# A first projection on scaled but not yet normalised inputs, with the norm and the shift put on its sums

**Profile.** One profiled execution on the slowest core, in us unless ns is written; L12 is line 12 of the kernel. 1 busy time (PEld: TensorE's weight loads), 2 busy tenths in 40 slices (PEclk: granted clock), 3 DMA queues, 4 the chain that ended last, 5 costly groups with the idle time before them and its releaser, 6 DMA issues.

```text
span 407.3 us, 7089 instructions; the slowest of 8 cores (402.6 to 407.3 us)
## 1 busy us (share of the span) xinstructions
PE 382.1 (94%) x2796; PEld 334.8 (82%) x2796; DVE 272.6 (67%) x540; ACT 182.5 (45%) x360; POOL 73.3 (18%) x67
## 2 busy tenths in 40 slices
PE   8979999999999599989998998989999999999992
PEld 6556777788879468989997998979999999998991
DVE  2689998986769966351587763466676676553554
ACT  3564457667931025374442344245433333334334
POOL 4500005452320198300072200000000000000000
PEclk9899999999999859995999999998888888888886
DMA  8998990062501403789889687999999999980001
GB/s 214 316 313 228 290 306 4 2 206 76 183 2 51 156 1 96 216 258 342 277 256 326 216 293 252 295 340 339 314 329 325 339 345 334 311 301 1 2 1 51
DMA packets 24851, 86.64 MB, mean 213 GB/s; under 512 B 2897, under 2 KB 4081, under 8 KB 24818
## 3 DMA queue, kind: packets, MB, share of 16 engines
q1 hardware_dynamic: 22658, 78.32, 59.4%
q10 hardware_dynamic: 2160, 7.87, 6.1%
HBM read 85.64 MB, written 0.54 MB: 212 GB/s over the span
## 4 chain that ended last, share of the span: by engine, by line
PE 70%; DVE 16%; DMA 6%; ACT 3%; issue 3%; SPq 1%; DVEq 0%; ACTq 0%
PE ps L1840 23%; PE ps L1447 6%; PE ps L1448 6%; PE ps L1451 6%; PE ps L1658 5%; PE ps L1724 4%; DMA x_t<-x_in 3%; DMA ada_late<-ada_in 3%; DVE inv_lanes L1238 3%; DVE sub_tmp L1234 3%; DVE ada_early L1046 2%; PE ps L1580 2%; PE ps L1526 2%; DVE x_t L1100 2%; PE ps L1706 2%
## 5 line engine op out<-in xcount | busy, mean ns | idle before, releaser
L1840 PEld LDWEIGHTS ps<-h,ring 128*128 128x128 f32 x704 | 96.5, 218 | 4.3 <-issue 1.7
L1840 PE MATMUL ps<-h,ring 128*128 128x130 f32 x704 | 97.6, 304 | 0.9 <-DVE h L1345 0.9
L1658 PE MATMUL ps<-h_ext,rest_raw 128*128 128x130 f32 (+2 forms) x320 | 42.9, 287 | 0.0
L1658 PEld LDWEIGHTS ps<-h_ext,rest_raw 128*128 128x128 f32 x320 | 40.3, 199 | 0.4
L1046 DVE SCALAR_TENSOR_TENSOR ada_late<-ada_late,c_act 128x1024 f32<-128x1024 f32 x24 | 31.0, 1300 | 4.5 <-DMA ada_late<-ada_in 4.5
L1359 DVE SCALAR_TENSOR_TENSOR cu<-ps,col,cu 128x128 f32<-128x128 f32 x44 | 15.4, 351 | 25.6 <-ACT cu L746 24.8
L1364 DVE TENSOR_TENSOR down_lo<-ring,down_hi 128x1024 fp32r<-128x1024 f32 x22 | 26.9, 1223 | 8.2 <-ACT down_hi L1010 8.2
L1447 PE MATMUL ps<-h_hi,wv_hi 128*128 128x512 f32 x64 | 26.9, 420 | 0.0
L1448 PE MATMUL ps<-h_lo,wv_hi 128*128 128x512 f32 x64 | 25.9, 405 | 0.0
L1451 PE MATMUL ps<-h_hi,wv_lo 128*128 128x512 f32 x64 | 25.9, 405 | 0.0
L746 ACT ACTIVATE cu<-ps,col 128x128 f32<-128x128 f32 x22 | 8.1, 367 | 37.2 <-PE ps L1840 37.2
(11 more groups left out here) (293 smaller groups left out, 761.2 us busy)
## 6 DMA issues: line engine op xcount, KB each, us to landing
ring<-wbig_in SPq DMA_DIRECT2D x74, 512.0 KB, 10.2
ada_late<-ada_in SPq DMA_DIRECT2D x24, 512.0 KB, 7.5
ada_early<-ada_in SPq DMA_DIRECT2D x16, 512.0 KB, 6.1
rest_raw<-wrest_in ACTq DMA_DIRECT2D x15, 512.0 KB, 6.8
x_t<-x_in SPq DMA_DIRECT2D x8, 512.0 KB, 9.6
ada_gate<-ada_in SPq DMA_DIRECT2D x8, 512.0 KB, 7.3
rest_raw<-wrest_in SPq DMA_DIRECT2D x5, 512.0 KB, 5.8
wv_raw<-wv_in SPq DMA_DIRECT2D x4, 512.0 KB, 8.8
```

The source lines that it names most:

```text
L1658: mm = pe.matmul(bank(rest_bank(i))[:, lo:EXT], rest_raw[REST_SLOT[i]][:, k, :], h_ext[:, k, lo:EXT], start=(k == 0), stop=(k == KT - 1))
L1840: mm = pe.matmul(dst[:, 0:OUT], w[:, k, :], h2[:, k, :], start=(k == 0), stop=(k == KT - 1))
```

**Old kernel.**

| what | value |
|---|---|
| time, median of 3 runs | 408.22 us (407.94 to 410.33) |
| the profiled execution's own time | 409.07 us |
| its span, slowest core | 407.3 us (402.6 to 407.3 over the cores) |
| TensorE busy | 382.1 us (94%) |
| VectorE busy | 272.6 us (67%) |
| ScalarE busy | 182.5 us (45%) |
| GpSimd busy | 73.3 us (18%) |
| mean granted TensorE clock, slowest core | 0.904 |
| HBM read | 85.64 MB |

**Task.**

```python
c_act = jax.nn.silu(c)
mod = (c_act @ ada_w[i] + ada_b[i])[:, None, :]            # 1024 -> 6 * 1024
sh1, sc1, gt1, sh2, sc2, gt2 = jnp.split(mod, N_MOD, axis=-1)
h = rmsnorm(x, norm1_w[i]) * (1.0 + sc1) + sh1
p = h @ w_in[i]
a_b, a_c, a_x, qkv, z, beta_logit, alpha = jnp.split(p, cut, axis=-1)
...
qkv = jax.nn.silu(causal_dwconv(qkv, conv_qkv_w[i]))       # width 4, zero ahead of the sequence
q, k, v = jnp.split(qkv.reshape(b, l, 3 * DN_HEADS, DN_HEAD_DIM), 3, axis=2)
beta = jax.nn.sigmoid(beta_logit)
g = -jnp.exp(a_log[i]) * jax.nn.softplus(alpha + dt_bias[i])
o = gated_delta_rule(l2norm(q), l2norm(k), v, g, beta)     # chunks, each with a triangular solve
```

**Change tried.** The loop of the key projection no longer waits for the norm. `h_hi` and `h_lo` are now the two parts of `x * scale1` alone. rstd is a factor of each position, so VectorE multiplies each finished PSUM tile of keys and values by it (`norm_keys`, `norm_values`, 1,024 elements each). The shift's share is a constant of each output channel: 96 small matmuls on quarters of the array (`shift_rows`) make it from `shift1` and the raw weights, it becomes a bias of the SiLU, and a small correction (`edge`) takes the missing taps off the first three positions. The squares of x are taken by ScalarE and summed by VectorE in the loop, and one pair of matmuls sums them over partitions at its end. The 8 scale sums come first, one to a tile; the 8 shift sums come after the loop. c is loaded and broadcast first, and x, key weights and scale rows are loaded tile by tile together. The beta/alpha rows leave the loop: 16 float32 matmuls on quarters after it. The value heads are placed later in TensorE's order: head 0 is spread over the key statistics and products, heads 1 and 2 come after the inversion's input has been sent. The normalisation and convolution of value head 0 stand within the inversion's steps. The low parts of the value weights stay on GpSimd, in another order. Ring slots and buffers are moved to fit.

```diff
+ADA_FIRST = [SC1 + k for k in range(KT)] + [SH1 + k for k in range(KT)]
...
 (sync)
+            sp.dma_start(c_row[0:1, :], c).then_inc(s.c_in, 16)
+            sp.dma_start(col[:, :], cols).then_inc(s.cols_in, 16)
             load_wk(0)
+            load_ada(0)
+            load_x(0)
+            for k in range(1, KT):
+                load_x(k)
+                if k >= ADA_SLOTS:
+                    sp.wait_ge(s.ada_dve, k - ADA_SLOTS + 1)
+                load_wk(k)
+                load_ada(k)
...
 (scalar)
+            for k in range(KT):
+                ada_arrived(act, k)
                 if k >= 4:
                     act.wait_ge(s.wk_used, k - 3)
+                act.activation(wk_hi[:, k % 4, :], wk_raw[:, k, :], ACT.Copy).then_inc(s.wk_hi, 1)
+                act.wait_ge(s.ada_dve, k + 1)
+                act.wait_ge(s.mod_base, 2)
+                act.activation(scale1[:, k:k + 1], ...).then_inc(s.mod1, 1)
+                act.wait_ge(s.mod1, k + 1)
+                act.wait_ge(s.x_in[k], 16)
+                for part in h_parts(k):
+                    act.activation(h_hi[:, k, part], x_t[:, k, part], ACT.Copy, scale=scale1[:, k:k + 1]).then_inc(s.h_hi, 1)
+                if k >= 4:
+                    act.wait_ge(s.x_add, k - 3)
+                act.activation(acc[:, :] if k == 0 else x_square[(k - 1) % 3][:, :], x_t[:, k, :],
+                               ACT.Square).then_inc(s.x_sq, 1)
...
 (vector)
+            def square_sum(k):
+                dve.wait_ge(s.x_sq, k + 1)
+                if k > 1:
+                    dve.wait_ge(s.x_add, k - 1)
+                dve.tensor_tensor(acc[:, :], acc[:, :], x_square[(k - 1) % 3][:, :], ALU.add).then_inc(s.x_add, 1)
...
+            ada_sum(0)
+            wk_low(0)
             for k in range(KT):
-                dve.wait_ge(s.mod1, 2 * k + 1)
-                for n, part in enumerate(h_parts(k)):
-                    dve.scalar_tensor_tensor(out=x_t[:, k, part], in0=x_t[:, k, part], scalar=scale1[:, k:k + 1],
-                                             in1=sq[0][:, part], op0=ALU.mult, op1=ALU.mult).then_inc(s.xn, 1)
+                if k + 1 < KT:
+                    ada_sum(k + 1)
+                h_low(k)
                 if k + 1 < KT:
                     wk_low(k + 1)
-                for i in range(2 * k + ADA_AHEAD, min(2 * k + ADA_AHEAD + 2, ADA_DVE)):
-                    ada_sum(i)
-                h_low(k)
+                    square_sum(k + 1)
...
+            def norm_keys(i):
+                dve.wait_ge(s.k_mm, i + 1)
+                dve.wait_ge(s.x_rs, 4)
+                dve.tensor_tensor(bank(2 * i, 2), bank(2 * i, 2), rs[:, :], ALU.mult).then_inc(s.scaled, 1)
+            def norm_values(j):
+                dve.wait_ge(s.v_mm, j + 1)
+                dve.tensor_tensor(bank(V_BANK[j], 2), bank(V_BANK[j], 2), rs[:, :], ALU.mult).then_inc(s.scaled, 1)
...
+            for i in range(8, 10):
+                ada_sum(i)
+            norm_keys(0)
+            norm_keys(1)
+            last_low()
+            dve.wait_ge(s.ba_mm, 4)
+            (ba_rows, two halves)
+            for i in range(10, ADA_DVE):
+                ada_sum(i)
+            (shift1; ba_terms)
+            k_conv(0, (1,))
+            (gates)
+            k_conv(0, (2, 3))
+            norm_keys(2)
+            (gates)
+            k_conv(1)
+            k_conv(2)
+            dve.wait_ge(s.kv_rows, 1)
+            (kv_shift; k_edges 0, 1, 2)
+            norm_keys(3)
+            k_conv(3)
+            k_edges(3)
+            coefficients(0)
+            system(0)
+            system(1)
+            coefficients(1)
+            system(2)
+            system(3)
...
 (inversion, step j)
+                if j == V0_NORM_AT:
+                    norm_values(0)
+                if j == V0_CONV_AT:
+                    v_conv(0)
+                    v_edges(0)
...
 (tensor)
             for k in range(KT):
                 if k == 0:
-                    pe.wait_ge(s.x_ln, 2)
-                    pe.wait_ge(s.ba_lo, 1)
+                    pe.wait_ge(s.c_ready, 2)
                 for half in range(2):
-                    pe.matmul(bank(6 + half)[0:4 * NH, :], ba_split[:, k, :], h_hi[:, k, halves[half]], ...)
...
+                if k == KT - 1:
+                    pe.wait_ge(s.x_add, KT - 1)
+                    for half in range(2):
+                        pe.matmul(bank(6 + half), ones[:, :], acc[:, half * BANK:(half + 1) * BANK],
+                                  start=True, stop=True).then_inc(s.x_stat, 1)
...
+            def shift_rows():
+                pe.wait_ge(s.k_conv, 3)
+                pe.wait_ge(s.wv_in, 16 * NH)
+                for at, count, weights in ((0, KF, ...wk_raw), (KF, 1, ...wk_last_raw), (NH, NH, ...wv_raw)):
+                    for k in range(KT):
+                        for q in range(NB):
+                            mm = pe.matmul(bank(1)[quarter(q), at * SUB:(at + count) * SUB]...,
+                                           shift1[:, k:k + 1].to_broadcast([P, SUB]), weights(k)[:, :, quarter(q)],
+                                           start=(k == 0), stop=(k == KT - 1))
+                mm.then_inc(s.kv_rows, 1)
...
             pe.wait_ge(s.wk_last_lo, 1)
-            half_tile(6, wk_last_hi, wk_last_lo, 1)
+            half_tile(6, wk_last_hi, wk_last_lo, 1, 0, 5)
+            fold()
+            half_tile(6, wk_last_hi, wk_last_lo, 1, 5, 7)
+            ba_shift_mm()
+            half_tile(6, wk_last_hi, wk_last_lo, 1, 7, KT)
+            pe.wait_ge(s.gate_dve, 3)
+            half_tile(6, wk_last_hi, wk_last_lo, 0, 0, 4)
             pe.wait_ge(s.gate_dve, 10)
             (gate matmuls)
+            shift_rows()
+            half_tile(6, wk_last_hi, wk_last_lo, 0, 4, KT).then_inc(s.k_mm, 1)
-            value_half(0, 0)
-            value_half(0, 1)
-            (statistics and products, value head 1 between them)
+            (statistics and products, value_half(0, 0) between them)
+            value_half(0, 1, 0, 4)
             to_lanes(0)
+            value_half(0, 1, 4, 6)
             to_lanes(1)
+            value_half(0, 1, 6, KT)
+            value_half(1, 0)
+            value_half(1, 1)
             value_half(2, 0)
             value_half(2, 1)
```

More of the change, by code:

```diff
@@ L55, with ada_count @@
 ADA_SLOTS = 4
+ADA_ASIDE = (12, 13)
+ADA_SLOT = [i % ADA_SLOTS for i in range(ADA_GT2)]
+ADA_SLOT[14], ADA_SLOT[15] = 0, 1
+def ada_count(i):
+    same = [j for j in range(i + 1) if ADA_SLOT[j] == ADA_SLOT[i] and j not in ADA_ASIDE]
+    return 16 * (len(same) + len([j for j in same if j < KT]))
 REST = ([("q", j) for j in range(NH)] + [("ax", j) for j in range(AT)] + [("ac", j) for j in range(AT)]
         + [("ab", j) for j in range(AT)] + [("z", j) for j in range(NH)])
-REST_SLOTS = 5
+REST_SLOTS = 4
 REST_EARLY = 4
@@ L411, in h_parts, with bias_col @@
             return [slice(0, BANK), slice(BANK, L)] if k == 0 else [slice(0, L)]
+        def bias_col(part, i):
+            return kv_bias[:, part * NH + i:part * NH + i + 1]
         def own(ap):
@@ L440, in load_ada @@
             def load_ada(i):
+                if i in ADA_ASIDE:
+                    sp.wait_ge(s.x_add, 5 + i - ADA_ASIDE[0])
+                    sp.dma_start(ada_place(i), ada[ADA_ORDER[i]]).then_inc(s.aside_in[i - ADA_ASIDE[0]], 16)
+                    return
                 if i < ADA_DVE:
                     if i >= ADA_SLOTS:
-                        sp.wait_ge(s.ada_dve, i - ADA_SLOTS + 1)
+                        sp.wait_ge(s.ada_dve, max(j for j in range(i) if ADA_SLOT[j] == ADA_SLOT[i]
+                                                  and j not in ADA_ASIDE) + 1)
                 elif i < ADA_DVE + ADA_SLOTS:
@@ L581, in _ @@
                                    ALU.subtract).then_inc(s.wv_lo, 1)
+            pool.wait_ge(s.kv_shift, 1)
+            shift = kv_shift[:, :, 0]
+            pool.tensor_tensor(kv_bias[:, :], shift, tap_sum[:, :], ALU.mult)
+            pool.tensor_tensor(kv_missing[:, :, :], missing[:, :, :], shift.unsqueeze(1).to_broadcast([P, 3, 2 * NH]),
+                               ALU.mult).then_inc(s.pool_step, 1)
+            pool.wait_ge(s.pool_step, EDGES_READY - 1)
+            for at in range(3):
+                ins = pool.tensor_tensor(edge[:, :, :, at], kv_missing[:, at, :].unsqueeze(2).to_broadcast([P, 2 * NH, TT]),
+                                         first_chunk[:, :].unsqueeze(1).to_broadcast([P, 2 * NH, TT]), ALU.mult)
@@ L736, in _ @@
[L736 to L743 removed]
+                act.wait_ge(s.x_stat, half + 1)
+                act.activation(rs[:, cs], bank(6 + half), ACT.Ln, bias=eps_col[:, 0:1],
+                               scale=1.0 / D).then_inc(s.x_rs, 1)
@@ L1126, in conv_tap, with conv4 @@
                                          op0=ALU.mult, op1=ALU.add).then_inc(done, 1)
-            def conv4(dst, src, part, j, first, done):
-                for lag in range(1, 4):
```

(62 more changed lines are left out.)

519 lines of the change are left out of this document (241 added, 278 removed).

**Outcome.**

| kernel | time, median | lowest to highest |
|---|---|---|
| before, same chip, 4 runs | 409.27 us | 407.94 to 411.76 |
| changed, 4 runs | 420.06 us | 418.66 to 421.97 |

A forecast was written before the change was run, and what follows sets the result against it. VectorE, not TensorE, was taken to set the end where the change acts. Inversion 4 us earlier, minus 2 for other value heads' norms, plus 3 from TensorE's clock: about 5 us, so 403 us, 8 times in 10 within 395 to 411.

The forecast's parts named there:

- The start and the end of the loop: Key loop: starts near 11 us after the first loads, rounds about 5.2 us, ends near 54, some 16 us earlier.
- The end of the key systems: VectorE behind the key loop: most of the 16 us is spent again, key systems end near 103, 6 us earlier.
- shift sums 9.7 us: VectorE behind the key loop: eight shift sums moved there cost 9.7 us.
- key norms 5: VectorE behind the key loop: four key norms cost 5 us.
- the rest 3: VectorE behind the key loop: beta/alpha rows, terms and edges cost 3 us.
- The inversion's end: Inversion on VectorE: input perhaps 2 us sooner, value head 0 adds 5.2; ends near 139, about 4 us earlier.
- TensorE no longer runs dry, 3 us back: TensorE ahead of the inversion's end: 5.3 us idle avoided; clock lost there and after gives back some 3 us.
- the other heads "about 2" us: Behind the inversion: norms of the value heads other than head 0 cost about 2 us more.
- The other side: Quarter matmuls, shift rows, edges wait at each hand-over: systems past 109, inversion near 148, kernel 412 us; chance of slower 0.16.

**Why the prediction was wrong.**

The prediction was 403 us, a gain of 5; the kernel took 420.06 us, a loss of 11.

**The main cause.** The change lets the key loop end 15.6 us sooner (69.8 to 54.2), but the stretch from there to the last step of the key systems grew from 39.3 to 59.1 us, by 19.8, which is 4.2 more than was won. VectorE holds in it what was taken out of the loop or added to undo it (the shift sums, the norms of the key tiles, the edges), and it waits there for GpSimd, ScalarE and TensorE, which take their work in an order that fits the new start badly. TensorE, with 13 of the 59 us idle and its clock at 0.88 in the mean, has its value heads left for the time behind the inversion's input. So the inversion's 32x32 result reaches TensorE, which turns it into rows, 10.8 us later on the slowest core (7.9 in the mean of all cores), and the first new values of the recurrence come 14.0 us later (12.3 in the mean). On another chip the loss at equal clock was 10.9 us (416.5 against 405.6), and three moves in the order of GpSimd, TensorE and ScalarE, with nothing left out, took 7.2 us of it back. Single parts, by experiment: with the shift sums cut from 1,024 to 64 columns the systems ended 4.9 us earlier and the cores took 4.0 us less at equal clock; with half a value head left out behind the inversion's input, at a clock of 0.81, the rows started 6.4 us earlier and the cores took 3.3 us less; with one ScalarE operation, the first tap of value head 3, moved forward, nothing left out, they took 5.7 us less than with the rows turned ahead of value head 3, a move that shows no gain of its own.

**The start and the end of the loop: right.** It was forecast to begin near 11 us and to end near 54, with a round of 5.2 us bound by the scale sum, high part, square and add. It began at 11.65 and ended at 54.2, in rounds of 4.96 us.

**The end of the key systems: the step that failed.** Forecast near 103, 6 us earlier than before; measured 113.3, 4 us later. The forecast took 16 us off for the early loop and added new work of VectorE: shift sums 9.7 us, key norms 5, the rest 3. These 17.7 us are more than the 16 won, so the terms as written give about 111 and not 103. What comes to about 102 is the same sum with a term that wasn't written: the convolution of value head 0, which stood in this stretch before with a wait of 5.0 us ahead of it, 9 us together, goes into the inversion. The kernel before, VectorE:

```profile
94.99 0.19 DVE L1121 TENSOR_TENSOR ps<-ps,col 128x21 f32<-128x21 f32 x1 [5.05 <-ACT v_t L746]
95.21 3.92 DVE L1125 SCALAR_TENSOR_TENSOR v_t<-ps,col,v_t 128x1023 f32<-128x1023 f32 x3
```

The new work was priced about right (the eight sums took 9.3 us, the norms 4.8). What stands in place of the 9 us that left are new waits, which the forecast put at nothing. The three edge additions, 128x24 elements each, took 5.94 us together; the fourth took 0.18. The timeline of the changed kernel has GpSimd and VectorE side by side: first the GpSimd subtraction and the first addition, then GpSimd's next four instructions, then VectorE's key decay:

```profile
83.48 2.34 POOL L638 TENSOR_TENSOR wv_lo<-wv_raw,wv_hi 128x1024 fp32r<-128x1024 f32 x1
83.63 2.23 DVE L1199 TENSOR_TENSOR k_t<-k_t,edge 128x24 f32<-128x24 f32 x1 [1.47 <-POOL edge L648]
```

```profile
85.78 7.45 POOL L655 TENSOR_TENSOR lt<-dec,gate_sums 128x1024 f32<-128x1024 f32 x4
```

```profile
89.49 1.94 DVE L1305 TENSOR_TENSOR key_decay<-chunk_decay,gate_sums 128x32 f32<-128x32 f32 x1
```

The first addition starts 0.15 us behind a GpSimd subtraction and ends with it, at 85.8. The next ones end with GpSimd's next instructions, 1.86 us each (7.45 for four), and so does the small key decay at 89.49. With GpSimd held back the three took 0.39 us, and the systems ended 2.3 us earlier, as other waits took up the rest. Then the coefficients of the second pair of heads waited 4.4 us for statistics that ScalarE had not come to: it had two table loads, four passes over the decays of the first pair and a copy of value weights in front of them. The edges had been priced as a part of 3 us and the waits not at all; these two places are some 10 us together, about the size of the miss. They don't add up simply: when one wait is taken out, a part of it turns up at the next.

**The inversion's end.** Forecast at 139 with value head 0 in it, measured at 151.0; most of the 12 us is the late end of the key systems. (The forecast's own terms, 6 and 2 us earlier and 5.2 us longer, give 140 before any wait.) The lengthening itself was priced well: input to result took 33.3 us in place of 27.5, 5.7 more against 5.2 forecast. But the prediction took VectorE to be the engine that ends last there, as it was before. TensorE now has no gap ahead of the rows: two value heads, four rest tiles and pieces of others are as long as the inversion or longer. At a clock near full the two end almost together, with the rows 0.1 to 0.8 us behind the result on six of eight cores. On the slowest core, at 0.92, the rows started at 153.7, 2.7 us behind the result; on a chip with that stretch at 0.81 they were 5.5 us behind it. There, with head 0 nearly left out of the inversion, the result came 5 us earlier and the rows did not move.

**TensorE no longer runs dry, 3 us back: right in place, wrong in sum.** The 5.3 us gap at the inversion's end is gone, and from 148 to 165 us the clock is 0.95 in place of 0.82. But the gaps reappeared ahead of it: 6.2 us from 82 to 88, until the slow edges, the SiLU and the first square of the keys are through, 3.4 at 64, and shorter ones; behind these two the clock stands at 0.5 for some 4 us. Then 4.8 us at 173.8, which was not foreseen at all:

```profile
173.64 3.92 DVE L1177 SCALAR_TENSOR_TENSOR v_t<-ps,col,v_t 128x1023 f32<-128x1023 f32 x3 [5.94 <-ACT v_t L792]
...
177.80 0.69 DVE L1358 COPY low<-ps 64x512 f32<-64x512 f32 x1
```

```profile
178.60 3.64 PE L1717 MATMUL ps<-lt,low 64*64 64x64 f32 x32 [4.76 <-issue]
```

(VectorE's timeline, then TensorE's.) The convolution of the last value head waits 5.9 us for a tap that ScalarE has placed behind the half products; the copy for the whole products stands behind the convolution on VectorE; and TensorE waits for the copy. The prediction gave the other heads "about 2" us behind the inversion by adding norms; it did not follow this chain over three engines. On all eight cores the convolution waits (5.6 to 8.3 us) and TensorE has the same gap of 4.8 us. Taking the tap forward gave 5.7 us.

**The other side.** The prediction named a serial chain over three engines and 412 us as the way to be slower. The chain is what happened, but the price was short by 8 us: it put the inversion's end near 148, measured 151.0, and nothing on the late tap behind it. The range, 395 to 411, didn't hold the time.

**What stays open.** Three moves that leave nothing out brought the cores from 416.5 to 409.3 us at equal clock, against 405.6 of the kernel before: GpSimd held back until the edges are on, the inversion's rows turned ahead of value head 3, and the first tap of value head 3 taken early. The 3.7 us that remain are not traced one by one; shortening the shift sums alone, which leaves work out, is worth 4.0. Whether the two would add up wasn't tried. What the rows moved alone give is not clear of the scatter. Nor is it shown why the changed kernel stands at a low clock on more cores: of 48 core spans on one chip 40 were under 0.86, of 56 of the kernel before one; and on another chip 28 spans of the kernel before stood above 0.96 and took 388.1 us, where the altered kernels had none above 0.945. So the loss differs from chip to chip: 434.3 against 410.4 us on one, 24 us in place of 11.

**What to carry to other kernels.**

An early start is worth only what the next serial stretch lets through: before moving work out of a loop, look at which engine's list it lands in, and whether that engine is the one that ends last there. Count waits as well as work. A list of small operations over three engines costs its hand-overs, and an engine that keeps a fixed order (here ScalarE) makes an early result wait for its late neighbours. When the other engine's filler is moved behind a point, add up how long it then is there, at the clock that is granted there: the same matmuls took about 34 us at a clock near full, which the 33 us of inversion just cover, and 38.8 us at 0.81, which they don't.

**What the runs showed of the hardware.**

**Small VectorE operations wait for whole GpSimd instructions.** 128x24 elements took 2.23 us for the first addition and 1.9 for each of the next two while GpSimd worked through instructions of 2.34 and 1.86 us, and 0.13 us each in the mean (0.39 for three) with GpSimd idle. The convolution steps, with one operand in PSUM and one in SBUF, took 3.92 us for three beside GpSimd or not. The Trainium skill, "SBUF — State Buffer", section "SBUF: two separate sides", states that the port pair that VectorE and GpSimd share is an exclusive lock for the whole instruction, and that VectorE needs it for an operation with two SBUF inputs, against a GpSimd instruction that reads SBUF. The trace agrees: the additions with edges (both inputs in SBUF) end with the GpSimd instruction that had started 0.15 us before them, the convolutions don't wait.

**A third value of the granted clock.** Beside 1.0 (2.4 GHz) and 0.5 (1.2 GHz, behind gaps) there are long stretches at 0.81, and where they lie differs from run to run. In the changed kernel, unaltered, on another chip (windows, core 2):

```profile
120.00:180.00 60.00, 59.22 (x461) 50.49 (x459) 42.58 (x80) 19.86 (x26) 25.54 (x21) 0.81 0.28 79
```

and in the kernel before on the first chip (core 4), where one such stretch ends:

```profile
240.00:300.00 60.00, 58.91 (x399) 56.51 (x399) 29.61 (x78) 22.50 (x52) 0.00 (x0) 0.79 0.87 284
300.00:360.00 60.00, 60.00 (x443) 56.87 (x442) 45.43 (x105) 26.93 (x61) 0.00 (x0) 0.96 0.93 309
```

The Trainium skill, "TensorE: Matmul & The Clock Gate", section "Seeing it yourself", states that a peak-current limit can take a whole die to 13/16 (81.2%) of its clock; the value agrees with the 0.81. It also states that the limit holds while the load lasts; in the window from 300 to 360 us above the clock is back at 0.96 in the mean with TensorE busy for all 60 us, and on all four cores of that die it is 1.00 from 320 to 360 us with TensorE busy throughout, so here the measurement differs. An early stretch makes the head of the changed kernel slower, where TensorE already is the later engine: at 0.81 the rows of the inversion started at 154.6 to 156.7 over the eight cores, against 149.7 to 154.3 at 0.89 to 0.97. A change of a few microseconds can therefore be judged only beside the kernel before on the same chip, and core against core at equal clock.
